# Writing the table of relative-position bias straight from six partitions of SBUF, without the copy in HBM

## The chip, the cores and the metric

The kernel runs on one core of a Trainium2 chip, as one launch. The metric is the device time of that core in microseconds.

## What is computed

One step of a hybrid encoder: 2,048 prompt rows and 64 sample rows of width 1,024, in fp32, go through an input LayerNorm and one layer. The layer projects each row once and feeds three head groups: a chunk-band softmax attention with a learned bias, a state-space mixer with a causal convolution, and a chunked gating. Their outputs are normed, projected and added, and a feed-forward block with a convolution follows. The change touches the bias of the attention:

```python
def rel_bias_lookup(table, rel):                       # table: 6 heads x 192
    idx = jnp.clip(rel, A_REL_MIN, A_REL_MAX) - A_REL_MIN
    return table[:, idx].astype(jnp.float32)

s = jnp.einsum('bcqhd,bckhd->bchqk', qc, kb).astype(jnp.float32) * ATT_SCALE
rel = jnp.arange(CHUNK)[:, None] + A_PAST_ROWS - jnp.arange(A_BAND)[None, :]
s = s + rel_bias_lookup(table, rel)[None, None]
```

The bias depends only on the distance of query and key, so along a row of keys each query reads the same clipped table, one element further along than the query below it.

## The kernel before

The program is a chain of seven stages (`project_rows`, `project_features`, `attention`, `ssd_and_gmlp`, `mix_out`, `ffn_up`, `ffn_down`). Each is a block of its own: all five engines finish it before the next begins. In a stage each engine has its own instruction list, and semaphores order them. SP and POOL issue most DMAs, and a wait in such a list holds back everything written behind it.

The change lies in the second stage, `project_features` (names beginning `pf_`). It multiplies the transposed, normed rows `xt` with 13 blocks of 128 columns of the input weights. The rows are cut into seven groups g of 304 columns (NG = 6, the seventh, shorter, has the sample rows too). For each group the engines go through the blocks j = 0 to 12:

- PE forms block j of group g: 24 matmuls (8 slices of the contraction, each three products, since every fp32 operand is split into a high and a low part), into one of eight PSUM banks.
- Blocks 0 to 5 are q and k: ACT copies the high part out of PSUM (L573), DVE the low part (L644), SP stores both to HBM (L484, L485). There are two buffers, so ACT waits for the two stores of block j-2 before it copies block j.
- Blocks 6 to 12 are x, B and C: ACT copies them (L595), DVE runs the convolution (L657 to L675), ACT applies SiLU (L585), SP stores (L489).
- Between blocks 5 and 6, ACT and DVE split the `xt` of the next group, which POOL has loaded (L504), into its two parts (L565, L631).

In group 0, PE first runs blocks 0 to 7 slice by slice as the weights arrive, and then blocks 8 to 12. PE may begin block j of group g only when ACT has copied 13g + j - 4 blocks: block 8 of group 0 needs four, block 9 five, block 10 six. This line sets it:

```python
wait_if(pe, evac_done, NM * g + j - 4)
```

POOL's list in this stage is: some small loads, the `xt` of group 1 (L504, after seven slices of weights are split), the bias work, two small constants that PE needs at the end of the stage (L538, L540), and then the `xt` of groups 2 to 6, each of them (but the first) behind a wait for the low part of an earlier group.

The bias work: `rel_bias` (6 x 192) is loaded reversed into `ext`, six partitions of SBUF, one head each (L520), and both ends are filled with the first and last value (L523, L524) to make 768 elements in a row. `ext` is stored to `rel_ext` in HBM (L526). From there one DMA (L529) writes `bias_rows`, 6 x 128 x 640 in HBM: for head h and query p, the 640 elements that begin at position 127 - p. Its completion is waited for at the end of POOL's list (L548). The third stage loads `bias_rows` into SBUF with one DMA from ACT (L1029).

Of the kernel before, what the change touches and what calls it, by code (L numbers as in the profile page):

```python
# [25 lines left out]
P = 128  # L26
# [7 lines left out]
HEADS = 6  # L34
# [13 lines left out]
WIN = CACHE + P  # L48
# [11 lines left out]
def alone(eng):  # L60

    eng.nop(nofuse=True)
# [37 lines left out]
def bc_row(ap1d, n):  # L100

    return ap1d.rearrange("(a n) -> a n", a=1).to_broadcast([P, n])
# [9 lines left out]
def make_identity(pool, ident, zero_done, ident_done):  # L112
    pool.memset(ident[:], 0.0).then_inc(zero_done, 1)
    pool.wait_ge(zero_done, 1)
    pool.affine_select(out=ident[:], in_=ident[:], compare_op=ALU.not_equal, fill=1.0, base=0,
                       pattern=[[-1, P]], channel_multiplier=1).then_inc(ident_done, 1)
# [258 lines left out]
def project_features(nc, d):  # L375
# [5 lines left out]
    with nc.cleanup_on_exit(), ExitStack() as ctx:  # L381
        m = Place(nc, ctx, "pf")
# [24 lines left out]
        ext = m.sb("ext", [HEADS, WIN + P])  # L407
# [17 lines left out]
        qk_stored = [m.sem("qk_stored0"), m.sem("qk_stored1")]  # L425
        xbc_stored = [m.sem("xbc_stored0"), m.sem("xbc_stored1")]
        state_stored = m.sem("state_stored")
        table_loaded, ext_done, ext_stored, bias_stored = m.sem("table_loaded"), m.sem("ext_done"), m.sem("ext_stored"), m.sem("bias_stored")

        def width(g):  # L430
            return ROWS - NG * GN if isinstance(g, int) and g == NG else GN

        def gcols(g):
            if isinstance(g, int):
                return slice(g * GN, g * GN + width(g))
            return bass.ds(g * GN, GN)
# [27 lines left out]
        with nc.Block() as block:  # L464
# [35 lines left out]
            @block.gpsimd  # L500
            def _(pool):
                def load_xt(g, p):
                    n = width(g)
                    pool.dma_start(xt[:, p, :, :n], d["xt"][:, :, gcols(g)]).then_inc(xt_loaded[p], 16)  # L504

                pool.dma_start(vec_rows[0:4 * NXBC, :], d["ssm_conv_w"].rearrange("c (m p) -> (c m) p", p=P)).then_inc(vec_loaded, 16)
                pool.dma_start(vec_rows[4 * NXBC:5 * NXBC, :], d["ssm_conv_b"].rearrange("(m p) -> m p", p=P)).then_inc(vec_loaded, 16)
                pool.dma_start(vec_rows[5 * NXBC:, :], d["state_ssm_conv"].rearrange("c (m p) -> (c m) p", p=P)).then_inc(vec_loaded, 16)
                make_identity(pool, ident, zero_done, ident_done)
                pool.dma_start(dt[:, 0:NT, :], d["dt_rows"][0:SEQ, :].rearrange("(t p) h -> p t h", p=P)).then_inc(dt_loaded, 16)  # L510
                pool.dma_start(dt[:NSMP, NT, :], d["dt_rows"][SEQ:ROWS, :]).then_inc(dt_loaded, 16)
                pool.dma_start(dt_bias[:], bc_row(d["ssm_dt_bias"], HEADS)).then_inc(dt_loaded, 16)
                pool.dma_start(a_row[:], bc_row(d["ssm_a_log"], HEADS)).then_inc(dt_loaded, 16)
                pool.memset(halo[:], 0.0).then_inc(halo_zeroed, 1)
                pool.wait_ge(w_hi_done, KD - 1)
                load_xt(1, 1)


                back = bass.AP(d["rel_bias"].tensor, REL - 1, [[REL, HEADS], [-1, REL]])
                pool.dma_start(ext[:, WIN - P - 1:WIN - P - 1 + REL], back, allow_slow_non_contiguous=True).then_inc(table_loaded, 16)  # L520
                pool.wait_ge(table_loaded, 16)
                lo, hi = WIN - P - 1, WIN - P - 1 + REL
                pool.tensor_copy(ext[:, 0:lo], ext[:, lo:lo + 1].to_broadcast([HEADS, lo]))  # L523
                pool.tensor_copy(ext[:, hi:], ext[:, hi - 1:hi].to_broadcast([HEADS, WIN + P - hi])).then_inc(ext_done, 1)  # L524
                pool.wait_ge(ext_done, 1)
                pool.dma_start(d["rel_ext"], ext[:]).then_inc(ext_stored, 16)  # L526
                pool.wait_ge(ext_stored, 16)
                by_query = bass.AP(d["rel_ext"].tensor, P - 1, [[WIN + P, HEADS], [-1, P], [1, WIN]])
                pool.dma_start(d["bias_rows"], by_query).then_inc(bias_stored, 16)  # L529

                def step(g, p, i):

                    if not isinstance(g, int) or g + 2 <= NG:
                        pool.wait_ge(xt_lo_done, g + 2)
                        alone(pool)
                        load_xt(g + 2, p)
                pool.wait_ge(w_lo_done, KD)
                pool.memset(ones[:], 1.0).then_inc(zero_done, 1)  # L538
                pool.wait_ge(zero_done, 2)
                pool.affine_select(out=upper[:], in_=ones[:], compare_op=ALU.is_ge, fill=0.0, base=0,  # L540
                                   pattern=[[1, P]], channel_multiplier=-1).then_inc(const_done, 1)
                step(0, 0, 0)
                step(1, 1, 0)
                with pool.Fori(1, NG // 2 - 1) as i:
                    step(2 * i, 0, i)
                    step(2 * i + 1, 1, i)
                step(NG - 2, 0, NG // 2 - 1)
                pool.wait_ge(bias_stored, 16)  # L548

            @block.scalar  # L550
            def _(act):
# [2046 lines left out]


STAGES = (project_rows, project_features, attention, ssd_and_gmlp, mix_out, ffn_up, ffn_down)  # L2600


# [10 lines left out]
```

## Time and profile before

| | |
|---|---|
| median of 3 runs | 2782.65 us (2781.46 to 2788.82) |
| the profiled execution: its own time | 2788.82 us |
| its span | 2787.3 us |
| PE busy in it | 2566.1 us, 92% |
| DVE, ACT, POOL busy | 59%, 38%, 6% |
| mean granted TensorE clock | 0.961 |
| the second stage | from about 290 to 622 us |

The profiled execution is one of the three and the slowest; the time is 1.5 us more than the span, which begins with the first instruction. Times in the text below are positions in the span of that execution. The trace records for each DMA its issue and its landing, and for each queue how many packets it moved in a window and how long they occupied the 16 DMA engines: q1 is the queue of SP, q0 that of POOL, q10 that of ACT.

### The profile page before, as it was taken

The page shows a single profiled execution, that of the slowest core. Times are in us where ns is not written, and L with a number is a line of the kernel's source. Part 1 is how long each engine was busy: PE and PEld are TensorE (multiplying, and loading weights), DVE is VectorE, ACT ScalarE, POOL GpSimd, SP SyncE. Part 2 cuts the span into 40 slices and gives each one's busy share as a digit, 9 for nine tenths or more (in the row PEclk, how much of TensorE's full clock was granted, in tenths as well). Part 3 has the DMA queues.
Part 4 walks back from the last instruction along what each step waited for, and adds up shares of the span by engine and source line. Part 5 has one row for each costly group of instructions (what it writes and reads, how often), then busy time and mean ns, then how long its engine had stood idle before and what let it go on. Part 6 is the DMA issues. An engine that isn't in the chain of part 4 may idle for free. (4 is left out here: it accounts for less than half of the span.)

```text
span 2787.3 us, 47013 instructions
## 1 busy us (share of the span) xinstructions
PE 2566.1 (92%) x15072; PEld 2356.2 (85%) x15072; DVE 1637.7 (59%) x3297; ACT 1056.0 (38%) x1997; POOL 167.4 (6%) x246
## 2 busy tenths in 40 slices
PE   6999699986998969995999989999999979999998
PEld 5888699985987857884899989999999967888885
DVE  5342365455775866666899986668666654333333
ACT  4444332224653222323555554445454542111111
POOL 0000100001000750110000000000000000000000
PEclk9999799997997979997999999999999989999999
DMA  6443633218452553445877788887888754222221
GB/s 200 137 155 124 204 114 108 74 58 199 113 118 83 175 190 140 162 143 182 261 252 245 243 267 276 257 260 233 255 256 257 230 181 137 87 79 83 88 78 51
DMA packets 411941, 470.49 MB, mean 169 GB/s; under 512 B 37994, under 2 KB 345180, under 8 KB 411826
## 3 DMA queue, kind: packets, MB, share of 16 engines
q1 hardware_dynamic: 396578, 416.47, 48.3%
q0 software_dynamic: 14480, 50.79, 5.5%
q10 hardware_dynamic: 784, 1.97, 0.2%
q8 instruction: 55, 0.90, 0.1%
q14 instruction: 44, 0.36, 0.0%
HBM read 314.48 MB, written 157.57 MB: 169 GB/s over the span
## 5 line engine op out<-in xcount | busy, mean ns | idle before, releaser
L2291 PE MATMUL fu_ps_a<-fu_x_hi,fu_w 128*128 128x354 f32 (+1 forms) x1056 | 347.6, 329 | 44.9 <-ACT fu_part L2068 16.6
L2293 PE MATMUL fu_ps_a<-fu_x_hi,fu_w 128*128 128x354 f32 (+1 forms) x1056 | 346.1, 328 | 0.0
L2292 PE MATMUL fu_ps_a<-fu_x_lo,fu_w 128*128 128x354 f32 (+1 forms) x1056 | 345.4, 327 | 0.0
L107 PE MATMUL fd_ps_y<-fd_w_hi,fd_h_hi 128*128 128x512 f32 (+1 forms) x748 | 292.5, 391 | 17.8 <-DVE fd_h_lo L2480 17.8
L108 PE MATMUL fd_ps_y<-fd_w_lo,fd_h_hi 128*128 128x512 f32 (+1 forms) x748 | 291.9, 390 | 0.0
L109 PE MATMUL fd_ps_y<-fd_w_hi,fd_h_lo 128*128 128x512 f32 (+1 forms) x748 | 291.6, 390 | 0.0
L2480 DVE TENSOR_TENSOR fd_h_lo<-fd_h_raw,fd_h_hi 128x256 fp32r<-128x256 f32 (+1 forms) x187 | 77.7, 416 | 311.4 <-ACT fd_h_hi L2452 311.2
L2291 PEld LDWEIGHTS fu_ps_a<-fu_x_hi,fu_w 128*128 128x128 f32 x1056 | 200.7, 190 | 53.1 <-ACT fu_part L2068 17.6
L107 PE MATMUL pf_ps_y<-pf_xt_hi,pf_w_hi 128*128 128x304 f32 (+1 forms) x728 | 222.7, 306 | 9.0 <-ACT pf_qk_hi L573 6.6
L2452 ACT CAST fd_h_hi<-fd_h_raw 128x256 fp32r<-128x256 f32 (+1 forms) x187 | 74.8, 401 | 404.6 <-PE fd_ps_y L109 397.3
L109 PE MATMUL pf_ps_y<-pf_xt_hi,pf_w_lo 128*128 128x304 f32 (+1 forms) x728 | 221.6, 304 | 0.0
L108 PE MATMUL pf_ps_y<-pf_xt_lo,pf_w_hi 128*128 128x304 f32 (+1 forms) x728 | 220.7, 303 | 0.0
L2292 PEld LDWEIGHTS fu_ps_a<-fu_x_lo,fu_w 128*128 128x128 f32 x1056 | 201.1, 190 | 0.0
L2293 PEld LDWEIGHTS fu_ps_a<-fu_x_hi,fu_w 128*128 128x128 f32 x1056 | 200.7, 190 | 0.0
L107 PEld LDWEIGHTS fd_ps_y<-fd_w_hi,fd_h_hi 128*128 128x128 f32 (+1 forms) x748 | 138.5, 185 | 51.5 <-DVE fd_w_lo L2518 17.0
L2291 PE MATMUL fu_ps_c<-fu_x_hi,fu_w 128*128 128x354 f32 (+1 forms) x528 | 173.8, 329 | 8.1 <-ACT fu_part L2087 8.1
L2292 PE MATMUL fu_ps_c<-fu_x_lo,fu_w 128*128 128x354 f32 (+1 forms) x528 | 172.4, 327 | 0.0
L2293 PE MATMUL fu_ps_c<-fu_x_hi,fu_w 128*128 128x354 f32 (+1 forms) x528 | 171.9, 326 | 0.0
L109 PEld LDWEIGHTS fd_ps_y<-fd_w_hi,fd_h_lo 128*128 128x128 f32 (+1 forms) x748 | 138.5, 185 | 32.0
L108 PEld LDWEIGHTS fd_ps_y<-fd_w_lo,fd_h_hi 128*128 128x128 f32 (+1 forms) x748 | 138.5, 185 | 31.3
L107 PE MATMUL pr_ps_y<-pr_w_hi,pr_xt_hi 128*128 128x512 f32 (+3 forms) x408 | 148.8, 365 | 4.7 <-DVE pr_xt_lo L306 4.7
L108 PE MATMUL pr_ps_y<-pr_w_lo,pr_xt_hi 128*128 128x512 f32 (+3 forms) x408 | 148.0, 363 | 0.0
(323 smaller groups left out, 5777.2 us busy)
## 6 DMA issues: line engine op xcount, KB each, us to landing
fu_w<-fu_w_split SPq DMA_DIRECT2D x176, 512.0 KB, 4.4
fu_w_raw<-ffn_w_in SPq DMA_DIRECT2D x132, 512.0 KB, 5.7
fu_w_split<-fu_w SPq DMA_DIRECT2D x44, 1024.0 KB, 4.5
fd_h_raw<-h_t SPq DMA_DIRECT2D x176, 128.0 KB, 2.1
h_t<-fu_val SPq DMA_DIRECT2D x88, 176.0 KB, 1.9
fd_raw<-ffn_w_out SPq DMA_DIRECT2D x22, 512.0 KB, 4.7
x_rows<-pr_xr SPq DMA_DIRECT2D x16, 512.0 KB, 2.8
xt<-pr_xt SPq DMA_DIRECT2D x16, 512.0 KB, 4.0
```

The source lines that it names most:

```text
L107: pe.matmul(out, lhs_hi, rhs_hi, start=first, stop=False)
L108: pe.matmul(out, lhs_hi, rhs_lo, start=False, stop=False)
L109: return pe.matmul(out, lhs_lo, rhs_hi, start=False, stop=last)
L2291: pe.matmul(out, wh, xh, start=first and k == 0, stop=False, skip_group_check=True)
L2292: pe.matmul(out, wh, xl, start=False, stop=False, skip_group_check=True)
L2293: last = pe.matmul(out, wl, xh, start=False, stop=k == KH - 1, skip_group_check=True)
L2452: act.copy(h_hi[:, x.slot, :, :x.n], h_raw[:, x.slot, :, :x.n]).then_inc(h_hi_done, 1)
L2480: dve.tensor_tensor(h_lo[:, x.slot, :, :x.n], h_raw[:, x.slot, :, :x.n], h_hi[:, x.slot, :, :x.n].bitcast(F32), ALU.subtract).then_inc(h_l ...
```

## The change

The DMA that writes `bias_rows` takes its source from `ext` in SBUF, by the same pattern of overlapping rows; the store of `ext` to `rel_ext` is gone, with one of the two completion semaphores. The wait that stood behind that store stays where it was in POOL's list, and is now a wait for `bias_rows` itself. The wait at the end of the list is gone.

```diff
-        table_loaded, ext_done, ext_stored, bias_stored = m.sem("table_loaded"), m.sem("ext_done"), m.sem("ext_stored"), m.sem("bias_stored")
+        table_loaded, ext_done, ext_stored = m.sem("table_loaded"), m.sem("ext_done"), m.sem("ext_stored")
...
                 pool.wait_ge(ext_done, 1)
-                pool.dma_start(d["rel_ext"], ext[:]).then_inc(ext_stored, 16)
+                by_query = bass.AP(ext[:].tensor, ext[:].offset + P - 1, [list(ext[:].ap[0]), [-1, P], [1, WIN]])
+                pool.dma_start(d["bias_rows"], by_query).then_inc(ext_stored, 16)
                 pool.wait_ge(ext_stored, 16)
-                by_query = bass.AP(d["rel_ext"].tensor, P - 1, [[WIN + P, HEADS], [-1, P], [1, WIN]])
-                pool.dma_start(d["bias_rows"], by_query).then_inc(bias_stored, 16)
...
                 step(NG - 2, 0, NG // 2 - 1)
-                pool.wait_ge(bias_stored, 16)
```

## Rows read from the trace of the kernel before

**Rows 1.** The page: busy time of each engine over the span.

```profile
PE 2566.1 (92%) x15072; PEld 2356.2 (85%) x15072; DVE 1637.7 (59%) x3297; ACT 1056.0 (38%) x1997; POOL 167.4 (6%) x246
```

**Rows 2.** Timeline of POOL, 318 to 352 us: start, duration, instruction, idle time before it.

```profile
317.33 0.90 POOL L504 DMA_DIRECT2D pf_xt<-xt  x1 [19.33 <-ACT pf_w_hi L554]
...
327.98 0.53 POOL L526 DMA_DIRECT2D rel_ext<-pf_ext  x1 [0.29 <-POOL pf_ext L524]
330.20 1.13 POOL L529 DMA_DIRECT2D pf_bias_rows<-rel_ext  x1 [1.69 <-DMA rel_ext<-pf_ext]
331.32 0.22 POOL L538 MEMSET pf_ones<- 128x128 f32 x1
331.62 0.29 POOL L540 TENSOR_SCALAR_AFFINE_SELECT pf_upper<-pf_ones 128x128 f32<-128x128 f32 x1
332.15 0.92 POOL L504 DMA_DIRECT2D pf_xt<-xt  x1 [0.24 <-issue]
351.93 0.89 POOL L504 DMA_DIRECT2D pf_xt<-xt  x1 [18.86 <-DVE pf_xt_lo L631]
```

**Rows 3.** DMA issues of the whole trace: KB each, median us to landing.

```profile
pf_xt<-xt POOLq DMA_DIRECT2D x5, 1216.0 KB, 8.4
qk_lo<-pf_qk_lo SPq DMA_DIRECT2D x36, 152.0 KB, 1.9
pf_bias_rows<-rel_ext POOLq DMA_DIRECT2D x1, 1920.0 KB, 18.6
at_bias<-pf_bias_rows ACTq DMA_DIRECT2D x1, 1920.0 KB, 9.2
```

**Rows 4.** Timeline of ACT, 327 to 350 us.

```profile
327.71 0.84 ACT L573 ACTIVATE pf_qk_hi<-pf_ps_y 128x304 fp32r<-128x304 f32 x2 [8.63 <-PE pf_ps_y L109]
331.16 0.42 ACT L573 ACTIVATE pf_qk_hi<-pf_ps_y 128x304 fp32r<-128x304 f32 x1 [2.61 <-DMA qk_lo<-pf_qk_lo]
332.19 0.42 ACT L573 ACTIVATE pf_qk_hi<-pf_ps_y 128x304 fp32r<-128x304 f32 x1 [0.61 <-DMA qk_lo<-pf_qk_lo]
341.79 0.42 ACT L573 ACTIVATE pf_qk_hi<-pf_ps_y 128x304 fp32r<-128x304 f32 x1 [9.18 <-DMA qk_lo<-pf_qk_lo]
346.08 0.42 ACT L573 ACTIVATE pf_qk_hi<-pf_ps_y 128x304 fp32r<-128x304 f32 x1 [3.86 <-DMA qk_lo<-pf_qk_lo]
```

**Rows 5.** Timeline of PE at its two idle times in this stretch, and at block 10.

```profile
332.67 0.41 PE L107 MATMUL pf_ps_y<-pf_xt_hi,pf_w_hi 128*128 128x304 f32 x1 [2.11 <-ACT pf_qk_hi L573]
342.27 0.62 PE L107 MATMUL pf_ps_y<-pf_xt_hi,pf_w_hi 128*128 128x304 f32 x1 [4.47 <-ACT pf_qk_hi L573]
...
347.97 0.30 PE L107 MATMUL pf_ps_y<-pf_xt_hi,pf_w_hi 128*128 128x304 f32 x1
```

**Rows 6.** Stretches of the stage: length, busy us of each engine, clock, DMA share, GB/s.

```profile
330.00:351.30 21.30, 14.72 (x77) 14.23 (x76) 4.55 (x6) 5.72 (x8) 2.56 (x4) 0.76 0.65 230
351.30:380.00 28.70, 28.70 (x209) 28.70 (x208) 17.98 (x49) 7.48 (x19) 0.89 (x1) 1.00 0.40 131
380.00:420.00 40.00, 40.00 (x290) 40.00 (x289) 25.48 (x69) 12.26 (x24) 0.88 (x1) 1.00 0.31 104
420.00:622.00 202.00, 198.11 (x1434) 197.40 (x1432) 101.82 (x256) 53.12 (x119) 1.77 (x2) 1.00 0.23 79
```

**Rows 7.** DMA queues from 330 to 332 us, and from 341 to 347 us: packets, MB, share of 16 engines.

```profile
q1 hardware_dynamic: 510, 0.54, 77.7%
q0 software_dynamic: 1, 0.00, 0.0%
...
q0 software_dynamic: 156, 0.80, 31.9%
q1 hardware_dynamic: 320, 0.34, 16.0%
```

**Rows 8.** Short stretches for DMA rates: the last two columns are DMA share and GB/s.

```profile
2783.00:2784.00 1.00, 0.00 (x0) 0.00 (x0) 0.00 (x0) 0.00 (x0) 0.00 (x0) 0.50 0.91 201
329.00:329.30 0.30, 0.30 (x5) 0.30 (x4) 0.20 (x1) 0.00 (x0) 0.00 (x0) 1.00 0.29 51
330.00:331.00 1.00, 0.56 (x5) 0.31 (x3) 0.00 (x0) 0.00 (x0) 0.80 (x1) 1.00 0.92 327
346.00:347.00 1.00, 1.00 (x6) 1.00 (x6) 0.41 (x1) 0.92 (x2) 0.00 (x0) 0.50 0.37 152
```

**Rows 9.** Timeline of SP, 326 to 350 us.

```profile
328.89 0.34 SPq L484 DMA_DIRECT2D qk_hi<-pf_qk_hi  x1
329.28 0.43 SPq L485 DMA_DIRECT2D qk_lo<-pf_qk_lo  x1
329.81 0.40 SPq L484 DMA_DIRECT2D qk_hi<-pf_qk_hi  x1
330.25 0.46 SPq L485 DMA_DIRECT2D qk_lo<-pf_qk_lo  x1
332.22 0.33 SPq L484 DMA_DIRECT2D qk_hi<-pf_qk_hi  x1
...
342.85 0.33 SPq L484 DMA_DIRECT2D qk_hi<-pf_qk_hi  x1
343.23 0.43 SPq L485 DMA_DIRECT2D qk_lo<-pf_qk_lo  x1
```

**Rows 10.** Landing of the stores of `qk_lo` issued in 341 to 350 us: min, median, max.

```profile
DMA to landing us min/median/max: 5.4/6.4/7.3
```

**Rows 11.** Timeline of ACT, 379 us: the split of the `xt` of group 2.

```profile
379.37 2.22 ACT L565 CAST pf_xt_hi<-pf_xt 128x2432 fp32r<-128x2432 f32 x1
```

## The prediction

> **What bounds the kernel now.** The page comes first: PE is busy for 92% of the span [rows 1], so a change counts if it makes PE idle or slows its clock. The work that is changed is issued by POOL at 328 us, in the second stage [rows 2]. So I read that stage in stretches [rows 6]: from 351.3 us on PE is never idle until the end of the stage, where it loses some 4 us, but from 330 to 351.3 us it issues 77 matmuls in 21.3 us. The stretch from 351.3 to 380 has 209 in 28.7 us, 0.137 us each, so 77 would take 10.6: some 10.7 us are lost in this hole. The timeline of PE shows why: it waits for ACT's copy of blocks 3 and 4 of group 0 [rows 5]. ACT waits for the stores of q and k, 9.18 us and 3.86 us [rows 4], although such a store lands in 1.9 us as a rule [rows 3]. The stores issued at 343 and 347 us took 7.3 and 5.4 us [rows 10]. What slows them is the bias DMA, issued at 330.20, landed 18.6 us later, at 348.8 [rows 2, 3]. So the changed DMA is not hidden today: it holds back small stores on which PE depends, and anything that makes it longer is paid for.
>
> **How that works, in rows.** From 341 to 347 us POOL's queue moved 156 packets with 0.80 MB, about 5.1 KB each (two rows of 2,560 B); 31.9% of 16 engines over 6 us is 30.6 us, so 0.196 us a packet [rows 7]. From 346 to 347 us, with almost nothing else in flight, the DMA share is 0.37, and 0.37 x 16 = 6 engines [rows 8]: the bias DMA runs on six engines, one for each head. A store of q or k (152 KB; 510 packets carried the 0.54 MB of four stores, rows 7) has 128 packets, eight on each engine, 0.05 us each. On an engine that has both queues to serve they alternate: a round of 0.196 + 0.05 = 0.25 us, and a pair of stores, 16 packets an engine, takes 4.0 us. ACT's copies of blocks 4 and 5 are 4.3 us apart [rows 4]; this fits. The bias DMA itself needs 64 packets an engine, 64 x 0.25 = 16 us, of its 18.6.
>
> **The change part by part.**
>
> *Removed: the store of `ext` and the wait behind it.* POOL issues the bias DMA at 327.98, not at 330.20, 2.2 us earlier [rows 2]. PE doesn't wait for POOL here, so the gain as such is nil. It moves the collision: today the bias packets begin some 2 us after the issue (one packet of POOL's queue before 332, rows 7), when the stores of blocks 0 and 1, issued 328.89 to 330.25 [rows 9], are through. Now they begin at about 329.9, with these stores.
>
> *Removed: the last wait of POOL's list.* The DMA had landed at 348.8 and the stage ends at 622. Nil. ACT's load of `bias_rows` in the next stage also comes much later. Nil.
>
> *Changed: the source is six neighbouring partitions of SBUF.* The trace has no long store from so few. The nearest rows are the last store of the kernel, 64 partitions, and the store of `ext` itself. With 64 partitions the engines are as busy as they can be, 0.91, and move 201 GB/s: 201 / (0.91 x 16) = 13.8 GB/s an engine. With 128 partitions it is 327 / (0.92 x 16) = 22.2, and the bias DMA has 152 / (0.37 x 16) = 25.7 [rows 8]. So engines wait for the source when it has fewer partitions: 64 partitions give 201 / 0.91 = 221 GB/s, as if they were eight paths of 27.6 GB/s, two engines at each. Six neighbours are then on one or two paths. The table of 6 x 128 x 640 x 4 B is 1.966 MB: on one path 71 us, on two with the heads split 3 to 3 36 us, 4 to 2 1.311 MB / 27.6 = 47.5 us, 5 to 1 59 us. The store of `ext` moved at least 51 GB/s for 0.3 us [rows 8], against one path. I take 47.5 us, the middle. The ends for the range: 16 us if the source costs nothing, as today, and 71 us. The last waiting engine then has a packet of 5.1 KB every 0.742 us (5,120 x 4 / 27.6 GB/s), instead of every 0.25.
>
> The Trainium skill has this as a rule: "SBUF — State Buffer", section "Door 1: The DMA port swizzle", puts partitions 0 to 3 on one port and 4 to 7 on another, with some 27 GB/s a port. By that the four heads would take 48 us; the trace's 64-partition store agrees with the rate.
>
> *What stands behind it: the stores of q and k.* The round on the slow engines becomes 0.742 us (the path is full, so the store's 0.05 us is covered by the other engines' reads), and a pair takes 16 x 0.742 = 11.9 us. All pairs are in one queue, so they land one after the other: pair 0 at 329.9 + 11.9 = 341.8, pair 1 at 353.7, pair 2 at 365.5, pair 3 at 377.4, which is when the bias DMA ends (329.9 + 47.5 = 377.4). ACT copies block 5 when pair 3 has landed: 377.4 instead of 346.08, 31.3 us later. PE starts block 10 half a microsecond after that, at 377.9 instead of 347.97 [rows 5]: 29.9 us. It comes out of idling, while today it comes out of block 9: block 9 took 342.27 to 347.97 = 5.7 us for 24 matmuls after the idle time, against 24 x 0.137 = 3.3 us, so 2.4 us more. Sum for PE: 32.3 us. From there on all goes as today, only later.
>
> *What stands behind it: POOL's list.* The wait now ends at about 378 us, and with it L538, L540 (for the end of the stage) and the load of the `xt` of group 2 are released: issued at 379, landed 8.4 us later [rows 3], 387.4. ACT splits it at 379.37 today [rows 11]. If the stage were on time this would cost 8 us. With the stage 32 us late ACT wants it at 411, and it is hidden. The `xt` of group 3 waits for the low part of group 1, as today.
>
> **Sum.** 0 - 0 + 32.3: about 32 us. The profiled execution would go from 2788.8 to 2821 us. It lies 6.2 us above the median of the runs; the median would go from 2782.65 to 2815 us, 1.1%.
>
> **The rivals.**
>
> *The long DMA, without so hard a collision.* If the packets are of one row, or an engine serves the store while its own read waits, the round halves: pairs take 6 us, and block 5 is copied at about 329.9 + 4 x 6 = 354, 8 us late, 10 with the clock. The stores of group 1 then run in the same traffic until 377, and the load of group 2 comes at 387 against a need at about 389. It gives 8 to 20 us, 2791 to 2803. In its mildest form only the load of group 2 counts, 8 us. For it: nothing in the trace shows an engine that waits for a source with two queues to serve.
>
> *Longer still.* With all on one path: 71 us, rounds of 5,120 x 6 / 27.6 = 1.11 us, 17.8 us a pair; block 5 is copied at 401, and the delay is 57 us, 2840. With 5 to 1, rounds of 0.93 us, 14.8 a pair, block 5 at 389 and 45 us, 2828. The 51 GB/s speak against one path.
>
> *Nothing changes.* Six engines read SBUF as fast as HBM: bias from 329.9 to 346, four pairs of 4 us land by 346, where ACT copies block 5 today (346.08). POOL waits until 347, and the load of group 2 lands at 356, long before 379. 2781 to 2785. Against it stands the 64-partition store, at 13.8 GB/s an engine.
>
> *Faster.* With the source in SBUF the DMA might be spread over all 16 engines: 1.966 MB at 355 GB/s (327 / 0.92) is 5.5 us, the collision shrinks, and PE gets back up to the 10.7 us of the hole: 2772. It decides if the DMA takes under some 10 us. Against it: the 3-dimensional pattern is the same, six heads outermost, and it gave six engines.
>
> **How the numbers follow.** The forecast (27 to 40 us) has 0.50, the milder collision (8 to 27) 0.24, longer (over 40) 0.10, nothing changes 0.13, faster 0.03. 0.3%, 8.3 us, is about what a measurement of this kernel can tell from no change. So slower 0.84, same 0.13, faster 0.03. The range from 2790 (milder) to 2829 (5 to 1) leaves out nothing changes, faster, and the one-path case: under 0.2.
>
> **What the profile after would show.** The bias DMA issued at 328 and landed 47 to 52 us later. POOL idle before L538 for about as long. ACT's waits for the stores near 12 us each, copies at 342, 354, 366 and 378, and PE's hole from 330 to about 381. DMA share near 0.4 with only some 41 GB/s of it for the bias. From there every instruction as before, 32 us later. I would be wrong if DMA engines serve the stores while their reads of SBUF wait, or if six partitions give more than 100 GB/s.

## The result and the profile after

| | before | changed |
|---|---|---|
| median | 2785.74 us (4 runs) | 2830.06 us (4 runs) |
| range | 2781.46 to 2792.62 | 2824.92 to 2832.82 |
| profiled execution, span | 2787.3 us | 2824.4 us |

The ratio is 1.0154, 95% interval 1.0126 to 1.0183: 1.5% slower, 35 to 51 us. The two profiled executions differ by 37 us. I had forecast 32 us and 1.1%, with a range that ended at 2829 us for a kernel before at 2782.65; the ratio puts the change at 2825.5 on that scale.

Where the time went is seen in four views of the changed kernel. First POOL's timeline (start, duration, instruction, idle time before it), which answers to [rows 2]:

```profile
326.95 1.10 POOL L527 DMA_DIRECT2D pf_bias_rows<-pf_ext  x1 [0.30 <-POOL pf_ext L524]
386.49 0.20 POOL L537 MEMSET pf_ones<- 128x128 f32 x1 [58.45 <-DMA pf_bias_rows<-pf_ext]
386.77 0.29 POOL L539 TENSOR_SCALAR_AFFINE_SELECT pf_upper<-pf_ones 128x128 f32<-128x128 f32 x1
387.29 0.92 POOL L504 DMA_DIRECT2D pf_xt<-xt  x1 [0.23 <-issue]
```

The bias DMA lasts from its issue at 326.95 to 386.4 us, 59.5 us instead of 18.6; its first packet starts at 328.86 and its last ends at 386.03, so 57 us of it are data. ACT's timeline answers to [rows 4]:

```profile
326.08 0.84 ACT L571 ACTIVATE pf_qk_hi<-pf_ps_y 128x304 fp32r<-128x304 f32 x2 [7.93 <-PE pf_ps_y L109]
347.14 0.42 ACT L571 ACTIVATE pf_qk_hi<-pf_ps_y 128x304 fp32r<-128x304 f32 x1 [20.22 <-DMA qk_lo<-pf_qk_lo]
363.54 0.42 ACT L571 ACTIVATE pf_qk_hi<-pf_ps_y 128x304 fp32r<-128x304 f32 x1 [15.97 <-DMA qk_lo<-pf_qk_lo]
379.99 0.42 ACT L571 ACTIVATE pf_qk_hi<-pf_ps_y 128x304 fp32r<-128x304 f32 x1 [16.03 <-DMA qk_lo<-pf_qk_lo]
386.73 0.42 ACT L571 ACTIVATE pf_qk_hi<-pf_ps_y 128x304 fp32r<-128x304 f32 x1 [6.32 <-DMA qk_lo<-pf_qk_lo]
```

From its first copy to that of block 5 ACT takes 386.73 - 326.08 = 60.7 us, before 346.08 - 327.71 = 18.4 [rows 4]: 42.3 us more, every wait one for a store. PE follows, as in [rows 5]:

```profile
364.01 0.62 PE L107 MATMUL pf_ps_y<-pf_xt_hi,pf_w_hi 128*128 128x304 f32 x1 [35.08 <-ACT pf_qk_hi L571]
380.46 0.62 PE L107 MATMUL pf_ps_y<-pf_xt_hi,pf_w_hi 128*128 128x304 f32 x1 [10.53 <-ACT pf_qk_hi L571]
387.20 0.41 PE L107 MATMUL pf_ps_y<-pf_xt_hi,pf_w_hi 128*128 128x304 f32 x1 [0.55 <-ACT pf_qk_hi L571]
```

PE begins block 10 at 387.20, 61.1 us after ACT's first copy, before 347.97 - 327.71 = 20.3: 40.9 us later. This execution happened to be 1.6 us ahead at ACT's first copy, so 39.3 should be left, and that is what the third stage inherits. POOL's first instruction there, changed kernel and kernel before:

```profile
664.55 0.20 POOL L113 MEMSET at_ident<- 128x128 f32 x1 [153.40 <-POOLq L381]
```

```profile
625.55 0.20 POOL L113 MEMSET at_ident<- 128x128 f32 x1 [153.74 <-POOLq L381]
```

39.0 us, about what the two executions differ by in all: the loss lies in this hole. The DMA queues of the changed kernel from 345 to 358 us, and from 360 to 380 us (packets, MB, share of 16 engines), answer to [rows 7]:

```profile
q0 software_dynamic: 118, 0.60, 35.4%
q1 hardware_dynamic: 241, 0.26, 6.7%
...
q0 software_dynamic: 93, 0.48, 23.7%
q1 hardware_dynamic: 302, 0.33, 5.2%
```

In the first stretch 5.7 engines (0.354 x 16) carry bias packets, 118 in 13 us, 46 GB/s. In the second only 3.8 do, 93 in 20 us, 24 GB/s: two heads are through and four are left on their path. A packet there takes 0.237 x 16 x 20 / 93 = 0.82 us, against 0.196 from HBM. The starts of the single packets, which the trace has too, show the turns: around 362 us, one engine carries a store packet for 0.053 us, then a bias packet for 0.78 us, then the next store packet. The 4-byte packet that ends each store takes a turn of its own.

### The profile page after: what moved, and what is told of

Its sections match the earlier page's. It is cut to its first block and busy times, and to the rows that moved or that the text cites. A ratio compares the mean times of both kernels' runs of the same rounds, so it can differ in the third digit from the quotient of the medians.

```text
span 2824.4 us, 47012 instructions
## 1 busy us (share of the span) xinstructions
PE 2564.3 (91%) x15072; PEld 2355.3 (83%) x15072; DVE 1637.9 (58%) x3297; ACT 1056.2 (37%) x1997; POOL 166.9 (6%) x245
## 5 line engine op out<-in xcount | busy, mean ns | idle before, releaser
L107 PE MATMUL pf_ps_y<-pf_xt_hi,pf_w_hi 128*128 128x304 f32 (+1 forms) x728 | 222.8, 306 | 48.4 <-ACT pf_qk_hi L571 46.2
L2289 PEld LDWEIGHTS fu_ps_a<-fu_x_hi,fu_w 128*128 128x128 f32 x1056 | 201.1, 190 | 54.2 <-ACT fu_part L2066 17.7
L107 PEld LDWEIGHTS pf_ps_y<-pf_xt_hi,pf_w_hi 128*128 128x128 f32 x728 | 139.7, 192 | 49.3 <-ACT pf_qk_hi L571 46.9
```

Of the source, the lines that this page charges most:

```text
L107: pe.matmul(out, lhs_hi, rhs_hi, start=first, stop=False)
L2289: pe.matmul(out, wh, xh, start=first and k == 0, stop=False, skip_group_check=True)
```

## The experiments

Each was timed beside the kernel before, whose medians in these sets of runs were 2782.6 to 2786.1 us. "To block 5" is ACT's time from its first copy of group 0 to that of block 5. "Stage" is the second stage in the trace, from POOL's first instruction in it to its first in the third: 333.0 us before. What lies behind the second stage took 2154 to 2165 us in all these traces, in no order, so a few microseconds are better read from the stage than from the whole time.

| run | median us | ratio, 95% interval | bias DMA, us | to block 5, us | stage, us |
|---|---|---|---|---|---|
| before | 2785.7 | 1 | 18.6 | 18.4 | 333.0 |
| changed | 2830.1 | 1.0154 (1.0126 to 1.0183) | 59.5 | 60.7 | 373.4 |
| e1 wait late | 2827.6 | 1.0168 (1.0133 to 1.0202) | not awaited | 63.8 | 377.7 |
| e3 every fourth partition | 2788.7 | 1.0027 (1.0008 to 1.0047) | 20.3 | 22.0 | 336.6 |
| e7 shifted by one | 2812.8 | 1.0106 (1.0072 to 1.0140) | 46.2 | 47.2 | 363.4 |
| e12 the same row | 2829.7 | 1.0174 (1.0137 to 1.0211) | 58.7 | 57.8 | 373.1 |
| e9 changed, six buffers | 2816.7 | 1.0102 (1.0079 to 1.0125) | 60.9 | 2.1 | 364.5 |
| e6 DMA last | 2820.3 | 1.0109 (1.0080 to 1.0138) | in groups 3 and 4 | - | 362.9 |
| e4 in stage one | 2788.4 | 1.0015 (0.9999 to 1.0032) | in stage one | 7.9 | 325.8 |
| e5 eight DMAs | 2788.8 | 1.0006 (0.9990 to 1.0022) | 4.4 to 9.1 each | 14.2 | 329.2 |
| e13 twice | 2785.7 | 1.0002 (0.9985 to 1.0019) | 18.1 and 23.6 | 20.7 | 334.6 |
| e14 twice in turn | 2790.2 | 1.0016 (0.9998 to 1.0033) | 19.0 and 17.7 | 18.0 | 333.7 |
| e8 before, six buffers | 2776.3 | 0.9956 (0.9939 to 0.9973) | 20.3 | 2.1 | 326.7 |

**POOL's wait, moved to the end of its list.**

```diff
-                pool.wait_ge(ext_stored, 16)
...
                 step(NG - 2, 0, NG // 2 - 1)
+                pool.wait_ge(ext_stored, 16)
```

> The changed kernel with POOL's wait for the bias DMA moved to the end of POOL's list, so that the two constants and the load of the xt of group 2 don't stand behind it. Theory A (the stores of q and k, held back on the DMA engines that read the six partitions, are the cost): the time stays at that of the changed kernel, 2822 to 2836 us; ACT's waits of 20, 16, 16 us stay, PE's first idle time stays near 35 us. Theory C (POOL's wait is the cost, since the xt of group 2 comes late): most of the 44 us come back, 2785 to 2795 us.

Nothing comes back. POOL issues the `xt` of group 2 at 331 us, not at 387, and the time stays at that of the changed kernel:

```profile
331.03 0.92 POOL L504 DMA_DIRECT2D pf_xt<-xt  x1 [0.23 <-issue]
```

The wait is not the cost. ACT's first wait was 28.1 us, not 20.2, the third 12.5, not 16.0; the four together are 61.7 us, against 58.5. The first ended here:

```profile
357.53 0.42 ACT L571 ACTIVATE pf_qk_hi<-pf_ps_y 128x304 fp32r<-128x304 f32 x1 [28.06 <-DMA qk_lo<-pf_qk_lo]
```

**The six heads on partitions 0, 4, ..., 20.** `ext` has 24 partitions; the table is loaded into every fourth, and the source is every fourth. POOL first fills `ext` with zeros, earlier in its list.

```diff
-        ext = m.sb("ext", [HEADS, WIN + P])
+        ext = m.sb("ext", [24, WIN + P])
...
-                by_query = bass.AP(ext[:].tensor, ext[:].offset + P - 1, [list(ext[:].ap[0]), [-1, P], [1, WIN]])
+                heads = ext[0:21:4, :]
+                by_query = bass.AP(heads.tensor, heads.offset + P - 1, [list(heads.ap[0]), [-1, P], [1, WIN]])
```

> The changed kernel with the six heads of ext on partitions 0, 4, 8, 12, 16 and 20, not 0 to 5; everything else alike. Theory A (four neighbouring partitions share one path of some 23 to 27 GB/s): each head has its own path, the DMA lands 17 to 20 us after its issue as it did from HBM, and the time is that of the kernel before, 2780 to 2792 us. Theory B (any read of SBUF by this pattern of overlapping, unaligned rows is slow, whatever the partitions): it lands after 59 us and the time stays at 2822 to 2836 us.

The decisive run. POOL's timeline:

```profile
328.92 1.10 POOL L530 DMA_DIRECT2D pf_bias_rows<-pf_ext  x1 [0.30 <-POOL pf_ext L526]
349.27 0.20 POOL L540 MEMSET pf_ones<- 128x128 f32 x1 [19.25 <-DMA pf_bias_rows<-pf_ext]
```

The same bytes by the same pattern from SBUF take 20.3 us, not 59.5: neither SBUF nor the pattern is slow, but which partitions are read. Some 36 of the 44 us are back. The other 7.5 (2 to 13 by the interval) are not. The trace has 3.6 us of it: block 5 comes after 22.0 us, not 18.4, and the stage is as much longer. This DMA too is issued right behind the table's filling; ACT's second wait, for the stores of block 1, is 7.6 us instead of 0.6, while the first is as before.

**The six heads on partitions 1 to 6.** The same edit with `ext[1:7, :]` of 8 partitions.

> The changed kernel with the six heads of ext on partitions 1 to 6, so that, if paths are blocks of four partitions, they fall 3 to 3 and not 4 to 2. Theory A: the longest path has three heads, the DMA takes 3/4 of its 57 us of data, 43, and lands some 45 us after its issue; a pair of stores takes 12.3 us, not 16.4; the time is 12 to 15 us under that of the changed kernel, 2814 to 2819 us. If all six share one path, or if blocks don't matter (theory B), it stays at 59 us and 2822 to 2836 us.

The bias DMA, issued at 327.63, lasts 46.2 us, 13 less than on partitions 0 to 5, by a shift of one partition:

```profile
373.83 0.20 POOL L540 MEMSET pf_ones<- 128x128 f32 x1 [45.11 <-DMA pf_bias_rows<-pf_ext]
```

The stage is 9.9 us shorter, and the time falls by some 17 us in the medians, 13 by the ratios, whose intervals overlap; it is the length of the DMA that tells the two apart clearly. The three lengths fit blocks that end between partitions 3 and 4, where the fullest block sets the length: 4 heads 57 us of data, 3 heads 44, 1 head 18 (each without the 2 us before the first packet). The waits within did not come evenly, 12.3 us each, as expected, but as 27.2, 7.7, 8.9 and 1.3.

**All 128 rows alike.** The bias is wrong here: every query reads the same 640 elements.

```diff
-..., ext[:].offset + P - 1, [list(ext[:].ap[0]), [-1, P], [1, WIN]])
+..., ext[:].offset + P, [list(ext[:].ap[0]), [0, P], [1, WIN]])
```

> The changed kernel, but each head's 128 rows are all the same 640 elements of ext (step 0 between the rows, not -1), so that no row begins at a shifted, unaligned element. This changes the computation: the bias is wrong. If the shifted starts cost bandwidth and are why the path of four heads gave 23 to 24 GB/s and not 27.6, the DMA lands after some 50 us and the time is 2815 to 2823 us. If they cost nothing (the rest being the store packets in between and the stores that read the same partitions), it lands after 59 us as in the changed kernel, 2822 to 2836 us.

```profile
387.49 0.20 POOL L537 MEMSET pf_ones<- 128x128 f32 x1 [57.60 <-DMA pf_bias_rows<-pf_ext]
```

58.7 us from the issue at 328.79. The shifted starts of the rows cost nothing that shows.

**Six buffers for q and k, in the changed kernel.**

```diff
-        qk_hi, qk_lo = m.sb("qk_hi", [P, 2, GN], F32R), m.sb("qk_lo", [P, 2, GN], F32R)
+        qk_hi, qk_lo = (m.over(name, raw_at + 8192 * i, [P, NQK, GN], F32R) for i, name in ((1, "qk_hi"), (2, "qk_lo")))
...
-                        if not (isinstance(g, int) and g == 0 and j < 2):
-                            act.wait_ge(qk_stored[j % 2], 32 * (NQK // 2 * g + j // 2))
+                        if not (isinstance(g, int) and g == 0):
+                            act.wait_ge(qk_stored[j], 32 * g)
```

> The changed kernel with the same six buffers. Theory A: blocks 2 to 5 of group 0 are copied without a wait, but their stores, and those of x, B and C behind them in SP's queue, still land 16 us a pair until the bias DMA ends at 386 us; ACT stops at the third SiLU, PE after 7 blocks more than in the changed kernel. 15 to 22 us of the 44 come back, 2806 to 2815 us. If the two buffers alone were the cause, all comes back, 2775 to 2785 us. If POOL's wait counts, now that PE is earlier (group 2's xt lands at 395), it shows as a wait of ACT for that load.

ACT copies all six blocks in 2.5 us, and then stands at the third SiLU:

```profile
328.80 2.49 ACT L572 ACTIVATE pf_qk_hi<-pf_ps_y 128x304 fp32r<-128x304 f32 x6 [7.81 <-PE pf_ps_y L109]
392.81 0.46 ACT L584 ACTIVATE pf_conv_out<-pf_conv 128x304 f32<-128x304 f32 x1 [51.36 <-DMA xbc_t<-pf_conv_out]
```

By the ratios 0.5%, some 14 us, come back, by the stage 8.9 us: between a fifth and a third of the loss, and less than the 15 to 22 us expected. The stores queue up all the same, and with them the next buffers.

**The bias DMA at the end of POOL's list.** The DMA and its wait stand behind the last `step` of POOL.

> The changed kernel with the bias DMA from six partitions issued at the end of POOL's list, at about 470 us, in the steady state of the groups. Theory A (each engine that reads the shared path gives SP's queue one packet in 0.9 us, wherever that happens): some 65 packets of SP an engine in 59 us, at 18 for a block of q or k and 9 for one of x, B or C, are five blocks, while PE would do 17; 35 to 42 us slower than before, 2815 to 2828 us. Rival: only the start of the pipeline in group 0 is so tender, and in the steady state the buffers hide it: 2785 to 2800 us.

Issued at 470.6, in the steady state. The stretch from 472 to 530 us, kernel before and this run (length, busy us of PE, PEld, DVE, ACT, POOL, clock, DMA share, GB/s):

```profile
472.00:530.00 58.00, 58.00 (x418) 58.00 (x418) 31.59 (x79) 16.54 (x33) 0.00 (x0) 1.00 0.25 83
```

```profile
472.00:530.00 58.00, 36.68 (x230) 35.91 (x228) 13.05 (x35) 4.31 (x11) 0.00 (x0) 0.83 0.38 69
```

PE has 230 matmuls where it had 418: 188 x 0.139 = 26 us lost by 530. The total is 30 us by the ratio (22 to 38), and the stage is 29.9 us longer. That is less than the 35 to 42 us expected: PE did 9.6 blocks in the stretch (230 / 24), not five. The start of the pipeline is not the only tender place.

**The whole bias work at the end of stage one** (HBM to HBM, as before; the lines moved behind POOL's `tiles` in `project_rows`).

> The kernel before, with the whole bias work (load of the table, filling, store to HBM, the DMA HBM to HBM) at the end of POOL's list in the first stage, where POOL is idle for 70 us. Theory A (the bias DMA held back the stores of q and k in the kernel before too, and cost it 10.7 us): PE's idle times of 2.1 and 4.5 us at the start of group 0's block 8 and 9 go, and so does most of the half-clock stretch; 9 to 11 us faster than before, 2774 to 2778 us. Rival: the first stage's stores are held back instead and its end moves, 2782 to 2790 us.

The hole in stage two is gone: block 5 comes after 7.9 us, not 18.4, and the stage is 7.2 us shorter. But POOL's first load of the second stage is issued later than the 292.56 us of the kernel before:

```profile
298.07 0.53 POOL L518 DMA_DIRECT2D pf_vec_rows<-ssm_conv_w  x1 [67.73 <-POOLq L120]
```

5.5 us later. The rival was right. In the first stage DVE now waits for a store of `x_rows`, whose DMA shares the time with the bias DMA; kernel before and this run:

```profile
234.73 1.28 DVE L297 SCALAR_TENSOR_TENSOR pr_xr<-pr_x,pr_mv,pr_g_bc 128x1024 f32<-128x1024 f32 x1 [0.90 <-DMA x_rows<-pr_xr]
```

```profile
240.51 1.28 DVE L312 SCALAR_TENSOR_TENSOR pr_xr<-pr_x,pr_mv,pr_g_bc 128x1024 f32<-128x1024 f32 x1 [7.65 <-DMA x_rows<-pr_xr]
```

Most of the collision moved there, 5.5 of 7.2 us, and the rest is too little for the timed runs to show.

**Eight DMAs of 16 queries each**, HBM to HBM.

```diff
+                for a in range(0, P, 16):
+                    by_query = bass.AP(d["rel_ext"].tensor, P - 1 - a, [[WIN + P, HEADS], [-1, 16], [1, WIN]])
+                    pool.dma_start(d["bias_rows"][:, a:a + 16, :], by_query).then_inc(bias_stored, 16)
```

> The kernel before, with its bias DMA (HBM to HBM) cut into eight of 16 queries each. If successive DMAs of six heads begin on successive engines, the 1.97 MB are spread over all 16: some 24 packets an engine instead of 64, all landed about 10 us after the first issue. Theory A (the stores of q and k stand behind these packets): ACT's wait of 9.2 us shrinks to 3 to 5 us and PE gets back 5 to 10 us of its hole, 2773 to 2779 us. Rival: all eight use the same six engines, or POOL's eight issues (some 1 us each) delay the load of group 2; 2780 to 2788 us.

They land 4.4 to 9.1 us after their issues. ACT's long wait is 6.9 us instead of 9.2, block 5 comes 4.2 us sooner, and the stage is 3.8 us shorter; 5 to 10 us were expected. The timed runs show no gain (1.0006), and their interval leaves room for less than 3 us. Why the stage's 3.8 us don't show in them is open.

**The table written twice**, the second DMA right behind the first, and then with POOL's wait for the first in between.

```diff
                 pool.dma_start(d["bias_rows"], by_query).then_inc(bias_stored, 16)
+                pool.wait_ge(bias_stored, 16)        # in e14 only
+                pool.dma_start(d["bias_again"], by_query).then_inc(bias_stored, 16)
```

> The kernel before (HBM to HBM), with the bias DMA issued twice in a row, the second into another tensor in HBM. Six engines are then occupied for about 33 us, not 16, but in the quick round of 0.25 us. Theory A (what costs is the round that each store packet of SP waits, not the time that the DMA takes): blocks of q and k still come every 4.3 us against PE's 3.3, the xt of group 2 lands near 370, before 379; 0 to 8 us slower than before, 2783 to 2793 us. Rival (the length of the DMA decides: 43 us more PE time for 41 us more DMA in the changed kernel): 15 to 20 us slower, 2798 to 2806 us.

The first try didn't do what it was for: the two ran beside one another (18.1 and 23.6 us to landing), not in turn. The second did:

> As the run with the table written twice from HBM, but POOL waits for the first bias DMA before it issues the second, so that the two don't run beside one another: some six engines are occupied from 332 to about 367 us, in the quick round of 0.25 us. Theory A (the round, not the length, costs): the second DMA meets stores of x, B and C and the first q and k of group 1, whose waits have slack at this round; 0 to 5 us slower than before, 2782 to 2791 us. Rival (length decides): 15 to 20 us slower, 2798 to 2806 us.

```profile
330.59 1.13 POOL L530 DMA_DIRECT2D pf_bias_rows<-rel_ext  x1 [1.70 <-DMA rel_ext<-pf_ext]
349.85 1.08 POOL L532 DMA_DIRECT2D pf_bias_again<-rel_ext  x1 [18.13 <-DMA pf_bias_rows<-rel_ext]
```

The engines are occupied until 367.6 us, 19 us longer than before, and no slowdown is clear of the noise: 0.16%, 4 us, the interval from -1 to 9. The stage is 0.7 us longer. The changed kernel paid about one microsecond for each of its 41 additional. So the length of the DMA costs little here; what each store packet waits behind costs.

**Six buffers in the kernel before.** The edit of e9, on the kernel before.

> The kernel before, with six buffers for q and k instead of two (laid over the raw weights, which are dead by then), so that in group 0 no copy of a block waits for a store. Theory A: PE's idle times of 2.1 and 4.5 us and the half-clock stretch after them go; 8 to 11 us faster than before, 2772 to 2776 us. Rival: the wait passes to the next thing in SP's queue, the stores of x, B and C, and the gain is under 5 us.

0.44% faster (0.27 to 0.61), 9.6 us less in the medians; the stage is 6.3 us shorter. The hole that the prediction found in the kernel before is real, and most of it can be had. The stretch that held it in [rows 6]:

```profile
330.00:351.30 21.30, 21.30 (x155) 21.30 (x154) 11.78 (x27) 5.41 (x8) 3.05 (x5) 1.00 0.77 272
```

155 matmuls instead of 77, at the full clock. 2.5 us of waiting are left a little later, where ACT waits 15.2 us for a store of x, B and C. This is the version that beats both kernels.

## Why the prediction was right

**The mechanism held, and the size was a quarter too small.** The stores of q and k stand behind the bias packets on the same DMA engines, and PE behind the stores: shown by ACT's four waits, by e9, where the stores' buffers alone give back between a fifth and a third, and by e8, which takes the same collision out of the kernel before.

**The source.** That six neighbouring partitions lie on two paths, four heads to two, is shown by e3 and e7; one path (71 us) and equal speed (16 us) are out. The rows before could not tell these cases apart; the prediction took this split as the middle one. This is also what the Trainium skill says in "SBUF — State Buffer", section "Door 1: The DMA port swizzle"; in its table partitions 1 to 6 fall three to three, and e7 agrees with 46.2 us against 59.5. Its 27 GB/s a port were not reached here: the path of four heads gave 24 GB/s on average, and 26 while four packets were in flight.

**The term that was mis-sized: 11.9 us for a pair of stores.** It took 16.4 us (347.14 to 363.54 to 379.99). Two factors:
- The round was taken as 0.742 us, from 27.6 GB/s and with the store's packet covered by the other engines' reads. It isn't covered: around 362 us a round is 0.78 us for the bias packet and 0.05 for the store's, 0.83 in all. The path itself was sized well (four packets of 5,120 B in 0.78 us are 26 GB/s). From 361 to 371 us four bias packets took 1.3 to 1.6 us, at moments when the packets of a new store ran on the other engines; why is open. On average 57 us of data over 64 packets are 0.89 us a round. e12 rules out the shifted rows as the reason.
- The pair was taken as 16 packets an engine. Each DMA also has a completion packet on every engine, so it is 18, and 18 x 0.89 = 16.0. In the kernel before 18 rounds of 0.246 us are 4.4 us and 16 are 3.9; 4.3 were measured. The first line of [rows 7] had it, and was misread: the 510 packets with 0.54 MB were not four stores of 128 packets, 0.62 MB, but 446 packets of data, some of the stores' packets having run before 330 us, and 64 small ones, 16 for each store. That the sum came near 4 x 128 was chance.

With the measured 16.4 us a pair, pair 2 would have landed at 329.9 + 3 x 16.4 = 379 us (measured 379.99), and the fourth pair, whose rest goes quickly once the bias DMA has ended, at about 388: a delay of 42 us instead of 31.3 for ACT, and 1.4 us less for PE, as in the prediction and as measured (42.3 and 40.9).

**The clock.** I added 2.4 us because block 10 would come out of idling. It did not: PE ran most of blocks 8 and 9 at 1.2 GHz, the lower of its two clock levels (granted clock 0.53 from 363.5 to 369.5 us and 0.51 from 380 to 386.3, after 35.1 and 10.5 us of idling; block 9 took 380.46 to 386.66). Both lie in the hole anyway, and block 10 followed 0.55 us after block 9. This term was wrong, and small; without it the forecast would have been 29.9 us, further from the measured time.

**What was costed at nothing.** POOL's wait and the late `xt` of group 2: nothing, by e1; ACT split it at 420.27 us, 33 us after its issue. The earlier issue of the DMA: probably not nothing, if the DMA is quick. In e3 block 5 comes 3.6 us later than before, as the DMA now meets the stores of block 1; the source is another there too, so the issue alone is not shown to be the reason. The prediction named this collision and put it into the pairs, but in the rival "nothing changes" its four pairs came out at no loss; e3 with the spread partitions is that rival's case, and it was 0.27% slower.

**The signs named ahead.** Issue at 328 and a wait as long on POOL: right in kind, 59.5 us instead of 47 to 52. Waits of ACT near 12 us: 20.2, 16.0, 16.0 and 6.3. Bias traffic of 41 GB/s: 46 and, once two heads were through, 24. Everything after it the same, only later: right, 39.0 us at the next stage. Neither sign of being wrong appeared: a store packet did wait while the engine's bias packet ran, and six partitions gave 34 GB/s (1.966 MB in 57 us), not over 100.

## What to carry to other kernels

A DMA that no engine waits for is not free: look at which small stores run on the same DMA engines, and who waits for these. Its price is the time that each of its packets holds an engine, times the packets of the small store (completion packets too), and hardly its own length; more buffers for the small store are a remedy, which took most of the hole out of the kernel before (e8), and under a third of the loss out of the changed one, whose packets hold an engine four times as long (e9). Before a large transfer is sourced from a few SBUF partitions, count how many of them share a block of four, and space them out.

## What the runs showed of the hardware that was not expected

SP's own issue of a store, 0.33 to 0.49 us as a rule, lasted far longer while its queue was backed up. SP's timeline in the changed kernel:

```profile
328.19 0.49 SPq L484 DMA_DIRECT2D qk_hi<-pf_qk_hi  x1
328.72 4.22 SPq L485 DMA_DIRECT2D qk_lo<-pf_qk_lo  x1
348.20 0.33 SPq L484 DMA_DIRECT2D qk_hi<-pf_qk_hi  x1
348.58 4.56 SPq L485 DMA_DIRECT2D qk_lo<-pf_qk_lo  x1
```

On partitions 1 to 6 one issue took 7.9 us, in e1 one took 8.1. It may be why the waits of e1 and e7 fell unevenly; that was not tried.

Two DMAs of six engines each, issued 1.1 us apart, landed after 18.1 and 23.6 us (e13), nearly as quickly as one alone. An engine that served both would have had 128 packets of 0.196 us, 25 us; all packets of the two lay within 22.2 us, so they did not share an engine.
